# Gate and up on the unnormalised stream, with the inverse root mean square multiplied into their results

### What is the reference?

```python
def rms_norm(x, w):
    xf = x.astype(jnp.float32)
    y = xf * lax.rsqrt(jnp.mean(xf * xf, axis=-1, keepdims=True) + NORM_EPS)
    return (y * w.astype(jnp.float32)).astype(x.dtype)
...
        h = h + rms_norm(mixed, norm_post_mix[l])
        u = rms_norm(h, norm_pre_ffn[l])
        ffn = (jax.nn.silu(u @ w_ffn_gate[l]) * (u @ w_ffn_up[l])) @ w_ffn_down[l]
        h = h + rms_norm(ffn, norm_post_ffn[l])
```

### What was edited?

The lead of gate and up no longer normalises x. The products take `h` times the norm's weight; the inverse root mean square, one number per token, is multiplied into the sums of each chunk afterwards.

- ACT scales each quarter of `h` by the weight straight into x's high part and squares it; DVE makes the low part from `h`, weight and high part in four `scalar_tensor_tensor` per quarter (`weighted_low`). Four multiplications, four copies, the squares' products on TensorE and the second root and reciprocal leave the lead.
- GpSimd sums the squares in five additions (`Lead.pool`), ahead of `ada_products`; TensorE sums over partitions in one product behind the third slab (`late_sum`); ACT's root and DVE's reciprocal stand behind the split of the fourth slab (`factor`). TensorE waits for the root before the second chunk, which writes the bank that held the sum.
- The first body (two chunks) is written out on PE, ACT and DVE, and the loops begin at 1.
- DVE multiplies each chunk's sum by the factor before the SiLU or the final multiplication.
- In every lead with a `Post`, the split of slab 1 moves ahead, and the scaling of the last quarter stands behind the root.

```diff
+        if self.folded is not None:
+            for g in range(BODY):
+                step(g, None)
+                if g == 1:
+                    self.folded.factor(eng, part)
         if self.ahead_trips > 0:
-            with eng.Fori(0, self.ahead_trips) as i:
+            with eng.Fori(0 if self.folded is None else 1, self.ahead_trips) as i:
...
-        nc.vector.tensor_tensor(tmp, ps, tmp, ALU.add).then_inc(core.summed.sem, 1)
+        if self.folded is None:
+            nc.vector.tensor_tensor(tmp, ps, tmp, ALU.add).then_inc(core.summed.sem, 1)
+        else:
+            nc.vector.tensor_tensor(tmp, ps, tmp, ALU.add).then_inc(core.unscaled.sem, 1)
+            dve.wait_ge(core.unscaled.sem, core.unscaled.base + q + 1 + trip)
+            nc.vector.tensor_tensor(tmp, tmp, bcast(self.folded.late, n), ALU.mult).then_inc(core.summed.sem, 1)
...
+                        if self.folded is not None and i is None and g == 2:
+                            self.folded.late_sum(pe)
...
+                if self.folded is not None:
+                    chunk(0, None)
+                    pe.wait_ge(*lead.root.at(lead.first() + 1))
+                    for q in range(1, self.body):
+                        chunk(q, None)
...
-        if self.weight is None:
+        if self.weight is None or self.late is not None:
             return
         for q in range(4):
             pe.wait_ge(*self.squares.at(n + q + 1))
...
+    def late_sum(self, pe):
+
+        m = self.m
+        pe.wait_ge(*self.squares_summed.at(1))
+        m.nc.tensor.matmul(m.ps[:, 7, 0:T], m.const("ones"), self.squared(0)[:, 0, :], start=True, stop=True).then_inc(*self.sums.up())
+
+    def pool(self, pool):
+
+        m, n, tt = self.m, self.first(), self.m.nc.gpsimd.tensor_tensor
+        acc = self.squared(0)
+        for q in range(1, 4):
+            pool.wait_ge(*self.squares.at(n + q + 1))
+            done(pool, tt(acc, acc, self.squared(q), ALU.add), m.pool_step)
+        done(pool, tt(acc[:, 0:2, :], acc[:, 0:2, :], acc[:, 2:4, :], ALU.add), m.pool_step)
+        tt(acc[:, 0, :], acc[:, 0, :], acc[:, 1, :], ALU.add).then_inc(*self.squares_summed.up())
+
+    def factor(self, eng, part):
+
+        m, n = self.m, self.first()
+        if part == "high":
+            eng.wait_ge(*self.sums.at(n + 1))
+            root_mean(m, m.ps[:, 7, 0:T], self.late, D).then_inc(*self.root.up())
+        else:
+            eng.wait_ge(*self.root.at(n + 1))
+            done(eng, m.nc.vector.reciprocal(self.late, self.late), m.dve_step)
...
+            to = self.x if self.late is None else m.x_hi
             for k in range(4 * q, 4 * q + 4):
-                ins = nc.scalar.activation(self.x[:, k, :], m.h[:, k, :], ACT.Copy, scale=self.weight[:, k:k + 1])
-            ins.then_inc(*self.scaled.up())
+                ins = nc.scalar.activation(to[:, k, :], m.h[:, k, :], ACT.Copy, scale=self.weight[:, k:k + 1])
+            ins.then_inc(*(self.scaled if self.late is None else self.high).up())
...
         if post is not None:
             nc.scalar.activation(post.x[:, 0:4, :], post.src[:, QUARTERS[3], :], ACT.Square).then_inc(*self.squares.up())
+            if stream is not None:
+                stream.high(act, 1)
             post.scale(act, 2)
-            post.scale(act, 3, 1)
             act.wait_ge(*self.sums.at(1))
             root_mean(m, m.ps[:, 0, 0:T], self.inv[:, 0, :], D).then_inc(*self.root.up())
-            if stream is not None:
-                stream.high(act, 1)
+            post.scale(act, 3, 1)
...
+        if self.late is not None:
+            for q in range(4):
+                act.wait_ge(*self.added.at(q + 1))
+                scale(q)
+                square(q)
+            return
...
+        def weighted_low(q):
+
+            dve.wait_ge(*self.high.at(q + 1))
+            for k in range(4 * q, 4 * q + 4):
+                ins = nc.vector.scalar_tensor_tensor(m.x_lo[:, k, :], m.h[:, k, :], self.weight[:, k:k + 1],
+                                                     m.x_hi[:, k, :].bitcast(F32), ALU.mult, ALU.subtract)
+            ins.then_inc(*self.ready.up())
...
-        gate_up.run(down, pool=ada_program, lead=lead)
+
+        def squares_and_ada(pool):
+            lead.pool(pool)
+            ada_program(pool)
+
+        gate_up.run(down, pool=squares_and_ada, lead=lead)
```

More of the change, by code:

```diff
@@ L82, in __init__ @@
         self.factor_ready = self.sig("factor_ready")
-        self.cross_copied, self.summed = self.sig("cross_copied"), self.sig("parts_summed")
+        self.cross_copied, self.summed, self.unscaled = self.sig("cross_copied"), self.sig("parts_summed"), self.sig("parts_unscaled")
         self.tmp = self.sb("tmp", [P, 2, CW // P, T])
@@ L366, in run @@
         self.post = post
+        self.folded = lead if isinstance(lead, Lead) and lead.late is not None else None
         self.begin(after)
@@ L405, in chunk @@
                         mm.then_inc(core.slab_used, 1)
+                        if self.folded is not None and i is None and g == 2:
+                            self.folded.late_sum(pe)
                 if lead is not None:
                     lead.pe(pe)
+                if self.folded is not None:
[3 more added lines that the diff above has]
+                        chunk(q, None)
                 if trips:
-                    with pe.Fori(0, trips) as i:
+                    with pe.Fori(0 if self.folded is None else 1, trips) as i:
                         for q in range(self.body):
@@ L438, in run @@
             core.summed.base += self.total
+        if self.folded is not None:
+            core.unscaled.base += self.total
         if self.kind == "mul":
@@ L1023, with __init__ @@
 class Lead:
-    def __init__(self, m, post, weight, x, shift=None, landed=None, ada=None):
+    def __init__(self, m, post, weight, x, shift=None, landed=None, ada=None, late=None):
         self.m, self.post, self.weight, self.x, self.shift, self.landed, self.ada = m, post, weight, x, shift, landed, ada
+        self.late, self.squares_summed = late, m.sig("squares_summed")
         self.inv = m.tmp[:, 1, 0:2, :]
@@ L1148, in ada_part @@
                     nc.vector.tensor_tensor(ada[:, 32:48], ada[:, 32:48], m.second("g_post_2"), ALU.mult)
+        def weighted_low(q):
[4 more added lines that the diff above has]
+            ins.then_inc(*self.ready.up())
         if post is not None:
+            if stream is not None:
+                stream.low(dve, 1)
             dve.wait_ge(*self.root.at(1))
@@ L1162, in dve @@
                     ada_part(0)
-            if stream is not None:
-                stream.low(dve, 1)
+                if self.late is not None and q:
+                    weighted_low(q - 1)
         if self.weight is None:
+            return
+        if self.late is not None:
+            weighted_low(3)
             return
@@ L2421, in first_block @@
         out_ret.run(gate_up, moves=reload, post=post)
-        lead = Lead(m, post, vec(l, "norm_pre_ffn"), m.a(MIX_AT, KT))
+        lead = Lead(m, post, vec(l, "norm_pre_ffn"), None, late=m.arena[:, FT, :])
         ada_program, ada_move = ada_products(m, a["w_ada_2"][0], l, lead.ready.at(4))
-        gate_up.run(down, pool=ada_program, lead=lead)
+        def squares_and_ada(pool):
+            lead.pool(pool)
+            ada_program(pool)
+        gate_up.run(down, pool=squares_and_ada, lead=lead)
         following = rwkv_projection(m, a, 1) if first else after
```

### What does the profiler show before the change?

The page is one execution under the profiler, slowest core; times in us unless marked ns, Lnnn a source line. Parts: engine busy times, 40 slices in busy tenths (PEclk is TensorE's granted clock), DMA queues, the critical chain, the costliest instruction groups (busy, mean ns, idle before and its releaser), DMA issues. The chain is left out here.

```text
span 4188.5 us, 60600 instructions
## 1 busy us (share of the span) xinstructions
PE 3723.1 (89%) x25774; PEld 3305.2 (79%) x25774; DVE 2038.7 (49%) x1984; ACT 1763.3 (42%) x1711; POOL 1663.8 (40%) x663
## 2 busy tenths in 40 slices
PE   7788888799999998787888799999998889979988
PEld 6787787688888887676878688888887788878777
DVE  4545532555555555544533555554555433244454
ACT  4415333544443444415343544444445324544433
POOL 0425555399990000324556299993000124540000
PEclk9999999899999999998989899999999979999999
DMA  5413334477774554413334477775554623335543
GB/s 169 140 52 107 113 116 142 153 231 238 235 238 171 181 190 131 141 52 96 106 118 131 138 238 234 240 235 176 191 181 159 201 63 106 121 103 186 165 151 121
DMA packets 380589, 655.51 MB, mean 157 GB/s; under 512 B 14912, under 2 KB 191952, under 8 KB 379504
## 3 DMA queue, kind: packets, MB, share of 16 engines
q1 hardware_dynamic: 365488, 598.24, 43.7%
q0 software_dynamic: 14912, 54.53, 3.8%
HBM read 645.37 MB, written 6.29 MB: 156 GB/s over the span
## 5 line engine op out<-in xcount | busy, mean ns | idle before, releaser
L213 PE MATMUL ps<-x_parts,w_hi 128*128 128x512 f32 x6160 | 2195.5, 401 | 120.7 <-ACTq L419 43.1
L184 ACT ACTIVATE w_hi<-weight_ring 128x2048 fp32r<-128x2048 f32 (+1 forms) x564 | 1065.8, 1890 | 1627.2 <-PE ps L214 1085.9
L214 PE MATMUL ps<-x_parts,w_lo 128*128 128x256 f32 x6160 | 1734.7, 282 | 0.0
L213 PEld LDWEIGHTS ps<-x_parts,w_hi 128*128 128x128 f32 x6160 | 1171.2, 190 | 418.9 <-issue 53.0
L192 DVE TENSOR_TENSOR w_lo<-weight_ring,w_hi 128x2048 fp32r<-128x2048 f32 x392 | 959.7, 2448 | 1073.7 <-ACT w_hi L184 1073.7
L192 POOL TENSOR_TENSOR w_lo<-weight_ring,w_hi 128x2048 fp32r<-128x2048 f32 (+1 forms) x172 | 792.5, 4611 | 1432.0 <-ACT w_hi L184 1431.9
L214 PEld LDWEIGHTS ps<-x_parts,w_lo 128*128 128x128 f32 x6160 | 1177.0, 191 | 0.0
L538 PE MATMUL ps<-x_parts,w_hi 128*128 128x256 f32 x2592 | 791.0, 305 | 138.7 <-POOL w_lo L192 76.2
L539 PE MATMUL ps<-x_parts,w_hi 128*128 128x256 f32 x2592 | 754.6, 291 | 0.0
L540 PE MATMUL ps<-x_parts,w_lo 128*128 128x256 f32 x2592 | 753.3, 291 | 0.0
L538 PEld LDWEIGHTS ps<-x_parts,w_hi 128*128 128x128 f32 x2592 | 519.5, 200 | 173.5 <-POOL w_lo L192 94.8
(11 more groups left out here) (389 smaller groups left out, 2639.5 us busy)
## 6 DMA issues: line engine op xcount, KB each, us to landing
weight_ring<-in_w_in SPq DMA_DIRECT2D x212, 1024.0 KB, 5.2
weight_ring<-in_w_ffn_gate SPq DMA_DIRECT2D x88, 1024.0 KB, 5.3
weight_ring<-in_w_ffn_up SPq DMA_DIRECT2D x88, 1024.0 KB, 5.3
weight_ring<-in_w_ffn_down SPq DMA_DIRECT2D x88, 1024.0 KB, 5.2
spare<-in_w_ada POOLq DMA_DIRECT2D x96, 512.0 KB, 4.4
weight_ring<-in_w_out SPq DMA_DIRECT2D x32, 768.0 KB, 4.8
weight_ring<-in_w_out SPq DMA_DIRECT2D x24, 1024.0 KB, 5.1
weight_ring<-in_w_br_a SPq DMA_DIRECT2D x8, 1024.0 KB, 5.1
```

The lines of the kernel that those rows point to most:

```text
L184: core.nc.scalar.activation(core.w_hi[:, g % 2, at], core.ring[:, (self.start + g) % RING, at], ACT.Copy)\
L213: mm(out, hi, core.x_parts[:, x, :, :].rearrange("p a t -> p (a t)"), start=first, stop=False)
L214: return mm(out[:, 0:T], lo, core.x_hi[:, x, :], start=False, stop=last)
```

### How fast was the old version?

| | |
|---|---|
| median of 3 runs | 4196.0 us (4189.69 to 4198.14) |
| the profiled execution | 4190.33 us, its span 4188.5 us |
| busy: PE, PEld | 3723.1 us (89%), 3305.2 us (79%) |
| busy: DVE, ACT, POOL | 2038.7 (49%), 1763.3 (42%), 1663.8 (40%) |
| mean granted TensorE clock | 0.945 of full speed |
| gate and up, first layer | 809 to 1320 us of the span |
| gate and up, second layer | 2396 to 2907 us of the span |

### Faster or slower?

About level: a run takes 0.48% more time than it did.

| | before | after |
|---|---|---|
| median of 5 runs | 4189.69 us (4184.62 to 4198.14) | 4213.23 us (4208.24 to 4217.78) |
| ratio, 95% interval | | 1.0048 (1.0035 to 1.0062) |
| the profiled execution | 4190.33 us, span 4188.5 | 4213.23 us, span 4211.4 |
| busy: DVE, ACT, POOL | 2038.7, 1763.3, 1663.8 us | 2091.6, 1706.3, 1715.1 us |
| mean granted TensorE clock | 0.945 | 0.943 |

The account below looks back on a forecast made before the run. TensorE was taken to be held by a pause in each layer's lead and short stalls on VectorE's low splits; -15 + 26 + 6 = +17 on a mean of 4194.6 gave 4212 us, forecast's own range 4200 to 4230, overall 4186 to 4236.

Parts of the forecast that it names:

- GpSimd gets in at about half of the new places: Main case for lead and epilogues: GpSimd delays VectorE at about half the new places; +17 us, chance 0.54.
- Term A: Lead of gate and up: first slabs start sooner, 7.5 us gained per layer, -15 in all, ends -24 and -9.
- the middle value: Lead: slab 2 starts 8.2 us sooner, chosen between 12.5 without GpSimd's delays and 5.9 with all of them.
- the dear end: Lead: slab 2 gains only 5.9 us if all GpSimd sums get in; up epilogue: all 17 contended chunks delayed, +20.
- Term B: Gate epilogue: the new multiplication lengthens the chain to the next splits by 1.3 us on 22 chunks, less slack; +26.
- the rival by place: Epilogues: GpSimd's instructions end before the next split, so splits fall from 2.71 towards 2.29; -19 us, about 4176, chance 0.09.
- Term C: Up epilogue: table loads leaving the loop give -6, the final multiplication waiting for GpSimd +12; +6, ends -12 and +20.
- nothing stretched: Rival for lead and epilogues: GpSimd stretches no new VectorE instruction; -4 us, about 4191, chance 0.27.
- the change does what it says: Denies the lead's late-root rival: inverse root late, TensorE waits at its late sum, A = -5, 4222; chance 0.06.
- the dearest case: Rival for lead and epilogues: every meeting of GpSimd and VectorE costs; +58 us, 4253, chance 0.04.

Follow-up runs that it names:

- run 5: Changed kernel with four of GpSimd's five sums of squares in the lead left out; 4196.99 us, ratio 1.0006 to the kernel before.
- run 1: Changed kernel without the multiplication by the inverse root in gate's and up's epilogues; 4165.47 us, ratio 0.9932 to the kernel before.
- the quiet pair: Changed kernel and kernel before, each with nearly all arithmetic of GpSimd's long program left out; 4183.11 and 4175.57 us.
- run 2: Kernel before with only the first body written out on ScalarE and VectorE, taking the table loads out of the loop; 4177.86 us, ratio 0.9950.
- run 9: Changed kernel with only up's final multiplication moved behind the next low split; 4207.90 us, ratio 1.0031 to the kernel before.
- runs 6, 9 and 11: Changed kernel with final multiplication moved; 6 and 11 also move SiLU, 11 puts the squares' sums on VectorE, two and three; 4164.43, 4207.90, 4144.21 us.
- run 3: Changed kernel with nearly all arithmetic of GpSimd's long program left out, sums of squares kept; 4183.11 us, ratio 0.9963 to the kernel before.

### Why was the prediction right, point by point?

The sum was right, +17 against +20.5 in the two stretches and +23.5 between the medians, and with it the sign and its cause: a gain in the lead, eaten up by the multiplication in the chain behind the next splits. The terms were not all of the right size, and errors in both directions cancelled. "GpSimd gets in at about half of the new places" describes none of the places: in the lead it cost nearly the full price, at the new multiplication nothing, and behind the up epilogue it held up 13 of 20 splits.

- **Term A, the first half, right:** the first slab 11.7 and 11.8 us sooner (10 to 13 forecast), and without GpSimd's sums a gain of 12.6 and 12.0 at slab 2 (run 5; 12.5 was worked out).
- **Term A, the middle value, mis-sized.** I took 8.2 and it was 5.8 in both layers, the dear end's 5.9: in the lead every meeting cost. The rows to trust were those of the two back-to-back additions, which I had called the nearest kind and then halved. The Trainium skill's page SBUF — State Buffer (Who interferes with whom) has this rule without a half; in the lead the trace agrees with it (5.99 against 1.67).
- **Term A, what it left out.** TensorE's new 5.3 us wait ahead of slab 2 is followed by eight pairs at half the clock, about 2.4 us in each layer. At slab 5 only 3.2 and 3.5 us of the gain are left, so A is -6.7 there instead of -15.
- **Term B, mis-sized, and a gain left out.** The forecast was +26 for the multiplication; it costs 22.0 at the gate chunks (run 1). The slack of half a microsecond, which I gave to six chunks and took from the 16 beside GpSimd, was there in effect at all 22, as the quiet pair shows: 15.9 with nothing beside it. The other 6 are meetings of the splits. Against the kernel before, the gate stalls rose only by 16.5, since without the multiplication they would have fallen from 8.5 to 2.9, which I had put at nothing. They averaged 25.0 / 22 = 1.1; six lay in the forecast's 1.5 to 2.5, and one above.
- **Term B, its reason.** That the multiplication itself would not be stretched was right: 1226 ns, in all kernels. The reason given (the GpSimd instruction held back by the split has just ended) is only argued: in GpSimd's rows of the first layer that instruction ends within 0.02 of the multiplication's start in 8 of 19 places, but 0.26 behind it in 11. It was read from a mean of 1.34 that hid one of 2.23 (three more in the second layer). The splits fell from 2.68 to 2.61 on average in the first layer (825 to 1285 us), a little in the direction of the rival by place and far from its 2.4; in the second they stayed (2.62 and 2.63, 2411 to 2871 us).
- **Term C, right in its sum, not in its parts:** +5.5 of up stalls against +6. Run 5, with the same epilogues, has 11.2 of up stalls and not 14.5, so the 5.5 is good to some 3 us. The forecast let the final multiplication wait for 1.1 us on 12 chunks, +12; all its stretching came to 5.3 us, mostly 0.16 at a time. What stalled TensorE was the split right behind it, 3.4 instead of 2.29 in 13 of 20 places, which I had in the dear end alone. And the table loads are worth -17.6 by themselves (run 2), far more than the -6 in the term. That +12 and -6 made the right sum is luck.
- **Not in the sum:** the last up chunk's multiplication lies open ahead of down, 1.26 in each layer, +2.5; and in the first layer two gate stalls of 2.75 and 1.98 were each followed by half-clock products, 11 pairs, about 3.2 us.

The measured parts: -11.5 at slab 2, +16.5, +5.5, +2.5, and about +8 of half-clock products, make +21 against the +20.5. The rivals: nothing stretched is out by the lead; faster by place is out by the time; the change does what it says, its late sum was not waited for; the dearest case held in the lead alone.

### What carries over to other kernels?

In this kernel an instruction added to an epilogue cost what it added to the chain up to the next split, not its busy time, and beside GpSimd the stretching of that split too. Before paying for it, look whether the instruction that closes the epilogue has to stand ahead of that split at all. Here the SiLU's result is needed four slabs later, and moving it and the final multiplication by one slab made the new multiplication free. And when a change rewrites a loop, build that rewriting alone: here it was worth 18 us and hid more than a third of what the multiplication costs.

### What was not expected of the hardware?

- A short stall sometimes sent TensorE to half its clock and sometimes not, and its length does not tell which. In the changed kernel one of 0.86 left the pace as it was, while behind one of 1.98 five pairs ran at half the clock. In run 9 one of 2.73 left it at full clock, and of two of 1.86 one was followed by five slow pairs and the other by none. Over all runs, 10 of the 17 stalls of 1.86 to 2.81 in gate and up were followed by four or five such pairs; the 163 shorter ones by none. TensorE after, behind the stall at 1224.11, and the clock in windows:

```profile
1224.11 0.64 PE L213 MATMUL ps<-x_parts,w_hi 128*128 128x512 f32 x1 [1.98 <-DVE w_lo L192]
...
1224.75 0.63 PE L213 MATMUL ps<-x_parts,w_hi 128*128 128x512 f32 x1
```

```profile
1222.00:1224.00 2.00, 0.13 (x2) 0.00 (x0) 2.00 (x1) 1.83 (x1) 1.75 (x2) 1.00 0.24 23
1224.00:1226.00 2.00, 1.89 (x6) 1.59 (x7) 1.95 (x2) 0.08 (x1) 2.00 (x2) 0.58 0.72 253
1226.00:1228.00 2.00, 2.00 (x9) 1.71 (x8) 0.76 (x1) 0.00 (x0) 2.00 (x1) 0.57 0.76 226
1228.00:1230.00 2.00, 2.00 (x14) 1.72 (x13) 0.00 (x0) 0.00 (x0) 1.84 (x3) 1.00 0.90 270
```

And behind the stall of 2.73 in run 9:

```profile
1029.20 0.51 PE L213 MATMUL ps<-x_parts,w_hi 128*128 128x512 f32 x1 [2.73 <-DVE w_lo L192]
```

```profile
1029.00:1031.00 2.00, 1.80 (x10) 1.57 (x11) 2.00 (x2) 0.00 (x0) 2.00 (x1) 1.00 0.76 253
```

- The same VectorE instruction form pays or not by what stands ahead of it: the new multiplication, 0.04 behind the sum that reads PSUM, took 1.23 in every kernel; the final one, 0.24 behind the sum in the kernel before, took 1.23 in 18 of 22 places and 2.23 in four. Behind the new multiplication it averaged 1.40 to 1.57, and moved right behind a split (runs 6, 9 and 11) 1.50 to 1.95. With GpSimd quiet it took 1.23 in 21 of 22 places (run 3).
